# Two evacuations moved ahead of a convolution's taps on VectorE, and one small copy put first on ScalarE

## The chip, the cores and the metric

The kernel runs as one program on the 8 cores of a Trainium2 chip. Each core takes 128 prompt positions as its own (with all positions before them as context) and one sampled sequence. The cores exchange nothing; each one reads its inputs from HBM and writes its own part of the outputs. The metric is the device time in microseconds (us) of the slowest core. Engines are named as in the profile: PE (TensorE matmul), DVE (VectorE), ACT (ScalarE), POOL (GpSimd), SP (the engine that issues most DMAs).

## The reference, cut to what matters

The layer is one decoder step with two head groups side by side. Cut to the part where the change lies:

```python
h = rms_norm(x, norm_mix)
proj = h @ w_in                     # FoX q,k,v,f and GDN q,k,v,a,b,z in one projection
qkv = concat([gq, gk, gv])          # the gated delta (GDN) group, 4 heads of 128
qkv_c = silu(causal_depthwise_conv(qkv, width 4))
cq, ck, cv = split(qkv_c)           # cq, ck are l2-normalised per head
o = gated_delta_chunked(cq, ck, cv, g, beta)
x = x + concat(fox_out, o) @ w_out
x = x + (silu(dwconv3(h2 @ W_gate) + b) * (h2 @ W_up)) @ w_down
```

All of it is float32. `h @ w_in` is done for all 1026 columns of a core (1024 positions, the sampled one, one of padding) in three groups of 342.

## The kernel before, in words

**Tiles of the projection.** `TILES` lists the 128-column units of `w_in` in the order in which PE takes them: gk0, gv0, gq0, gk1, gq1, gv1, gq2, gk2, gq3, gv2 and so on. The unit's place in the list is `u`: u=3 is the second GDN key head (gk1), u=4 a query head (gq1), u=5 the second GDN value head (gv1), u=6 gq2, u=7 the third key head (gk2). Units of keys and values are wide: each has three groups g = 0, 1, 2 of 342 columns. Units of queries and gates have one group of 134 columns.

**How PE computes a wide group.** `project` (L661) splits weights and activations in a high and a low part and issues three matmuls for each of 8 slices of the contraction (L193 to L195): 24 matmuls for one group, all into one PSUM bank. The high part of the weights, `w_hi`, is made by ACT (`split`, L1199), the low part, `w_lo`, by POOL (L563). A narrow unit is one set of 8 float32 matmuls (L681), which the profile counts as 16.

**PSUM banks.** After the first seven results (`PROJ_AT`, L101), the projections rotate through four banks (`proj_bank`, L115). A new group waits at L664 until DVE has taken the result that lay in its bank four places before (`proj_before`, L120): the semaphore `proj_out` counts DVE's evacuations in their order. The group (7, 0), the first of gk2, uses the bank that (5, 0), the first of gv1, has filled; between them lie (5, 1), (5, 2) and (6, 0).

**Evacuation and convolution.** `conv_out(u, n, g)` (L1528) waits for the matmuls of the group (`proj_done`) and for the token scale of its columns (`rstd_ready`), multiplies the bank by `rstd` and puts the product into one of two `ext` buffers (`ext[:, n % 2]`). For the third group it takes two instructions (340 columns and 1). `context` (L1539) puts the last few columns in place and reports `ext_ready`. Then ACT does the first tap of the width-4 convolution (`first_tap`, L1268, reports `tap_done`), and DVE the other three (`taps`, L1548: three passes over 1028 columns at L1553, the last of which reports `conv_done`). ACT then applies SiLU (L1321) and, for keys, squares (L1326, `k_squared`); PE sums the squares (`key_sums`, L708, matmuls at L713); ACT turns the sums into factors (`key_rstd`, L1294, with `Ln` at L1229 and `Exp` at L1232); DVE scales the head (L1696).

**What sets the order.** Each engine's program is written out by hand in one loop over `TILES` and runs strictly in that order. On DVE (L1671 to L1734) a unit's own evacuations stand before its taps. The table `out_early` (L1672) names units whose evacuations were done before the loop comes to them: unit 1 whole, and unit 3 whole, at L1684 to L1687, in front of the taps of unit 1. For u=3 DVE does in this order: `context`, the evacuation of u=4 (`delta_own_out`), `taps` of gk1, `gate_columns` (L1610, small copies), the scaling of the first key head (L1696). Then it comes to u=5 and its three evacuations. On PE (L776 to L819) `key_sums(0)` stands behind (5, 0), `turn_gates` (L716, matmuls from L719) behind (5, 1), and `key_sums(1)` behind (7, 0); it waits for `k_squared` of gk1 and for `small_raw` of `gate_columns`.

**The start.** ACT issues the DMA of `params`, waits for it (L1235) and then for the first piece of `x` (`high_parts`, L1237), which it scales into `x_hi`. Before its first `ACTIVATE` ACT has to load a function table; that instruction is put in automatically, and before the change it stands behind the wait for the first piece of `x`. PE runs 38 warm-up matmuls (L768) and then waits for `w_lo` and `x_lo` of the first unit, which DVE makes from `w_hi` and `x_hi` (L1498, L1560). `rstd` is written for the first time much later, by `token_rstd` (L1219), also on ACT.

Of the kernel before, what the change touches and what calls it, by code (L numbers as in the profile page):

```python
# [28 lines left out]
NG = 3  # L29
# [186 lines left out]
def program(nc, t):  # L216
# [5 lines left out]
    def sb(name, shape, dt=F32, scope=None):  # L222
        return (scope or stack).enter_context(nc.sbuf_tensor(name, shape, dt))

    with stack:
# [10 lines left out]
        params = sb("params", [P, 3 * KC + 4])  # L236
# [39 lines left out]
        rstd = sb("rstd", [P, WIDE], scope=first)  # L276
# [113 lines left out]
        def rstd_made(h):  # L390
            return 2 * h + 2
# [63 lines left out]
        def gdn_channel(u):  # L455
            kind, h = TILES[u]
            return ("gq", "gk", "gv").index(kind) * GH + h
# [737 lines left out]
        def _(act):  # L1195
# [37 lines left out]

            act.dma_start(params[:], t["params"]).then_inc(S["params_in"], 16)
            act.wait_ge(S["params_in"], 16)  # L1235

            def high_parts(g, tiles=range(KC)):  # L1237
                for k in tiles:
                    for piece, (a, b) in enumerate(X_PIECES[g]):
                        if k == a:  # L1240
                            act.wait_ge(x_in_sem[g][piece], 16)
                    copy(x_hi[:, k, group(g)], x_in[g][:, k], norms[:, k, 0:1]).then_inc(S["x_hi_ready"], 1)
# [247 lines left out]
        def _(dve):  # L1490
# [20 lines left out]
            def evacuate(key, g, out, in_, cols, factor=None):  # L1511

                rows = out.shape[0]
                if factor is None:
                    return dve.tensor_tensor(out, in_, rstd[0:rows, cols], ALU.mult)  # L1515
                return dve.scalar_tensor_tensor(out=out, in0=in_, scalar=factor, in1=rstd[0:rows, cols], op0=ALU.mult, op1=ALU.mult)

            def source(key, g=0):
                r = PROJ_AT[key, g]
                dve.wait_ge(S["proj_done"], r + 1)  # L1520
                return ps[:, proj_bank(r)]
# [6 lines left out]
            def conv_out(u, n, g):  # L1528
                src, a = source(u, g), g * GRP
                dve.wait_ge(S["rstd_ready"], g + 1)  # L1530
                w = min(GRP, SEQ - a)
                if g == 0 and n >= 2:
                    dve.wait_ge(S["tap_done"], n - 1)
                ins = evacuate(u, g, ext[:, n % 2, CTX + a:CTX + a + w], src[:, 0:w], slice(a, a + w))
                if w < GRP:
                    ins = evacuate(u, g, ext[:, n % 2, EXT - 1:EXT], src[:, w:w + 1], slice(SEQ, SEQ + 1))
                ins.then_inc(S["proj_out"], 1)

            def context(u, n):  # L1539
                ch, e = gdn_channel(u), ext[:, n % 2]  # L1540
                if n == 0:
                    dve.wait_ge(S["conv_in"], 48)
                dve.tensor_copy(e[:, CTX + SEQ:EXT - 1], gconv[:, ch, TAPS:])
                dve.drain()
                dve.tensor_copy(g_tail[:, ch, 0:CTX], e[:, SEQ:SEQ + CTX])
                dve.tensor_copy(g_tail[:, ch, CTX:], e[:, EXT - CTX:EXT]).then_inc(S["ext_ready"], 1)

            def taps(u, n, dst):  # L1548
                dve.wait_ge(S["tap_done"], n + 1)
                for i in range(1, TAPS):  # L1550
                    if i > 1:
                        dve.drain()
                    ins = dve.scalar_tensor_tensor(out=dst, in0=ext[:, n % 2, i:i + CONV], scalar=gconv[:, gdn_channel(u), i:i + 1], in1=dst,  # L1553
                                                   op0=ALU.mult, op1=ALU.add)
                ins.then_inc(S["conv_done"], 1)
# [67 lines left out]
            def query_taps(heads):  # L1623
                dve.wait_ge(S["q_tap"], 1)
                for i in range(1, TAPS):
                    dve.drain()
                    for h in heads:
                        ins = dve.scalar_tensor_tensor(out=q_gdn[:, h], in0=q_ext[:, h, i:i + QCONV], scalar=gconv[:, h, i:i + 1], in1=q_gdn[:, h],
                                                       op0=ALU.mult, op1=ALU.add)
                ins.then_inc(S["q_conv"], 1)  # L1630
# [38 lines left out]
                ins.then_inc(a_dve[s].sem, 1)  # L1669

            n = 1  # L1671
            out_early = {1: NG, 3: NG}  # L1672
            for u, (kind, h) in enumerate(TILES):
                if kind in ("gk", "gv"):
                    if u:
                        for g in range(out_early.get(u, 0), NG):
                            conv_out(u, n, g)
                            if (kind, h) == ("gv", 2) and g < 2:
                                query_taps(range(2 * g, 2 * g + 2))
                        context(u, n)  # L1680
                        if u + 1 in OWN_UNITS:
                            delta_own_out(u + 1)
                        if u == 1:
                            conv_out(3, 2, 0)  # L1684
                            gate_logs()
                            conv_out(3, 2, 1)
                            conv_out(3, 2, 2)  # L1687
                        taps(u, n, (k_gdn if kind == "gk" else v_gdn)[h])
                        if u == 1:
                            gate_rows()  # L1690
                        if (kind, h) == ("gk", 1):
                            gate_columns()
                        n += 1
                    for head in SUMS_AFTER.get((kind, h), ()):
                        dve.wait_ge(S["k_rstd"], rstd_made(head))
                        dve.tensor_tensor(k_gdn[head], k_gdn[head], sq_k, ALU.mult).then_inc(S["k_scaled"], 1)  # L1696
                    if (kind, h) == ("gv", 1):
                        dve.wait_ge(S["small_exp"], 1)
                        dve.scalar_tensor_tensor(out=small[:, KB], in0=small[:, BETA], scalar=-1.0, in1=small[:, EG], op0=ALU.mult, op1=ALU.mult).then_inc(S["small_ready"], 1)
                if kind == "gz" and TILES[u - 1][0] == "fk":  # L1700
                    delta_own_out(u)
                if kind == "fq":
                    evacuate(u, 0, q_fox[:, h], source(u)[:, 0:OWNC], own, SCALE).then_inc(S["proj_out"], 1)
                if (kind, h) == ("gk", 3):
                    dve.wait_ge(S["forget_lo"], 1)
                    dve.scalar_tensor_tensor(out=forget, in0=forget_hi.bitcast(F32), scalar=const("takes_hi")[0:2 * FH], in1=forget_lo,
                                             op0=ALU.mult, op1=ALU.add).then_inc(S["forget_ready"], 1)
                if (kind, h) == ("gk", 3):
                    dve.wait_ge(S["forget_hi"], 3)
                    dve.tensor_tensor(decay_lo, gates[R_A:R_B], decay_round.bitcast(F32), ALU.subtract).then_inc(S["forget_ready"], 1)  # L1710
                if (kind, h) == ("fv", 2):
                    dve.wait_ge(S["q_rows_zero"], 1)
                    for head in range(FH):
                        rows, j = slice(head % 2 * FD, (head % 2 + 1) * FD), head // 2
                        ins = dve.tensor_copy(q_rows[rows, j, head % 2 * HALO:(head % 2 + 1) * HALO], q_fox[rows, j, CTX:CTX + HALO])
                    ins.then_inc(S["q_rows_ready"], 1)
                if kind == "fk":
                    dve.drain()
                    for g in range(NG):
                        wide_out(u, g, k_fox[:, h])  # L1720
                        if g == 0:
                            exponent(h)
                        if g == 1:
                            product(h)
                    if h == FT4 - 1:
                        dve.wait_ge(S["q_rstd"], rstd_made(0))
                        dve.tensor_tensor(q_gdn.rearrange("p h n -> p (h n)"), q_gdn.rearrange("p h n -> p (h n)"), sq_q, ALU.mult).then_inc(S["q_scaled"], 1)
                if kind == "fv":
                    dve.wait_ge(S["tap_done"], 2 * GH)
                    if h >= 2:  # L1730
                        dve.wait_ge(S["vf_ready"], h - 1)
                    for g in range(NG):
                        wide_out(u, g, ext[:, h % 2])
                    dve.drain().then_inc(S["vf_out"], 1)  # L1734
# [361 lines left out]
```

## Time and profile before

| what | value |
|---|---|
| median of 3 runs | 494.69 us (494.28 to 495.05) |
| the profiled execution's own time | 495.89 us |
| its span on the slowest core (core 0) | 494.1 us |
| spans of the 8 cores | 489.7 to 494.1 us |
| mean granted TensorE clock, core 0 | 0.983 |
| PE busy | 473.3 us, 96% of the span |
| DVE, ACT, POOL busy | 258.1, 197.1, 113.4 us |

The span runs from the first to the last instruction of the core; the 1.8 us between it and the execution's own time lie around it. All rows are from core 0 unless another core is named. A granted clock of 1.00 is 2.4 GHz, and 0.50 would be 1.2 GHz through a whole stretch. In a timeline a row that ends in a bracket says how long the engine was idle before it and who ended that.

### The profile page before, as it was taken

How to read it: one execution, taken by the hardware profiler on the slowest of the kernel's cores; microseconds unless marked ns; L12 is line 12 of the kernel's file. 1: busy time of each engine (PE TensorE's matmuls, PEld its weight loads, DVE VectorE, ACT ScalarE, POOL GpSimd, SP SyncE). 2: the span in 40 equal slices, each digit the busy share in tenths (PEclk: the TensorE clock that was granted, in tenths of full speed). 3: DMA queues.
4: the chain of work that ended last, by engine and by line, in shares of the span. 5: the costliest groups of instructions: out<-in, count | busy, mean ns of one | idle time of the engine just before them, and what ended most of it. 6: DMA issues, size and time to landing. Idle time of an engine off the chain costs nothing.

```text
span 494.1 us, 9676 instructions; the slowest of 8 cores (489.7 to 494.1 us)
## 1 busy us (share of the span) xinstructions
PE 473.3 (96%) x3911; PEld 448.1 (91%) x3911; DVE 258.1 (52%) x628; ACT 197.1 (40%) x348; POOL 113.4 (23%) x165
## 2 busy tenths in 40 slices
PE   7999997999999999999999999899999999999994
PEld 7888986999989999999996688888999999999994
DVE  3778889557786223212313668466447666662002
ACT  4897984646696342101104645433132110002101
POOL 1002203034244211167876170000020000000000
PEclk9899998999999999999998999899999999999998
DMA  7981212022220242220016400349589999896701
GB/s 191 320 237 44 66 65 85 1 86 86 86 85 2 86 114 100 29 101 2 1 47 108 171 3 23 153 146 321 176 306 304 329 299 288 293 298 226 260 1 43
DMA packets 29196, 68.96 MB, mean 140 GB/s; under 512 B 11240, under 2 KB 13680, under 8 KB 28768
## 3 DMA queue, kind: packets, MB, share of 16 engines
q1 hardware_dynamic: 28400, 63.84, 41.3%
q0 software_dynamic: 320, 4.23, 2.3%
q8 instruction: 31, 0.51, 0.4%
q10 hardware_dynamic: 432, 0.28, 0.2%
q14 instruction: 13, 0.11, 0.1%
HBM read 65.62 MB, written 2.72 MB: 138 GB/s over the span
## 4 chain that ended last, share of the span: by engine, by line
PE 85%; ACT 5%; DVE 3%; DMA 2%; issue 1%; DVEq 1%; ACTq 1%; POOL 1%; SPq 0%
PE ps L1167 16%; PE ps L193 11%; PE ps L194 11%; PE ps L195 11%; PE ps L1186 8%; PE ps L681 3%; PE ps L1100 2%; PE ps L1119 2%; DMA k_fox<-in_x 2%; PE ps L1134 2%; PE ps L884 2%; PE ps L899 2%; PE ps L713 1%; PE ps L918 1%; PE ps L759 1%
## 5 line engine op out<-in xcount | busy, mean ns | idle before, releaser
L193 PE MATMUL ps<-x_hi,w_hi 128*128 128x342 f32 x384 | 127.7, 333 | 7.1 <-DVE ext L1515 3.5
L194 PE MATMUL ps<-x_lo,w_hi 128*128 128x342 f32 x384 | 123.9, 323 | 0.0
L195 PE MATMUL ps<-x_hi,w_lo 128*128 128x342 f32 x384 | 123.7, 322 | 0.0
L193 PEld LDWEIGHTS ps<-x_hi,w_hi 128*128 128x128 f32 x384 | 73.3, 191 | 10.5 <-DVE ext L1515 3.7
L1167 PE MATMUL ps<-h_ffn,dense_ring 128*128 128x131 f32 (+1 forms) x704 | 79.4, 275 | 0.0
L1167 PEld LDWEIGHTS ps<-h_ffn,dense_ring 128*128 128x128 f32 x704 | 79.2, 191 | 0.0
L194 PEld LDWEIGHTS ps<-x_lo,w_hi 128*128 128x128 f32 x384 | 73.4, 191 | 0.6
L195 PEld LDWEIGHTS ps<-x_hi,w_lo 128*128 128x128 f32 x384 | 73.4, 191 | 0.0
L563 POOL TENSOR_TENSOR w_lo<-ring,w_hi 128x1024 fp32r<-128x1024 f32 x14 | 35.2, 2515 | 156.5 <-ACT w_hi L1197 156.5
L1553 DVE SCALAR_TENSOR_TENSOR kv_gdn<-ext,gconv,kv_gdn 128x1028 f32<-128x1028 f32 x24 | 42.3, 1761 | 10.0 <-ACT kv_gdn L1197 8.8
L1186 PE MATMUL ps<-f_act,dense_ring 128*128 128x129 f32 x352 | 40.0, 274 | 0.0
L1186 PEld LDWEIGHTS ps<-f_act,dense_ring 128*128 128x128 f32 x352 | 39.6, 191 | 0.0
L1515 DVE TENSOR_TENSOR ext<-ps,rstd 128x342 f32<-128x342 f32 (+2 forms) x44 | 17.9, 442 | 40.1 <-PE ps L195 38.2
L1197 ACT ACTIVATE w_hi<-ring 128x1024 fp32r<-128x1024 f32 (+1 forms) x17 | 17.0, 1002 | 47.8 <-PE ps L195 47.1
L1477 ACT ACTIVATE f_conv<-f_conv 128x131 f32<-128x131 f32 x22 | 6.9, 313 | 67.2 <-DVE f_conv L1977 67.2
L681 PE MATMUL ps<-v_fox,ring 128*128 128x134 f32 x192 | 24.0, 277 | 0.0
L1515 DVE TENSOR_TENSOR k_fox<-ps,rstd 128x342 f32<-128x342 f32 (+2 forms) x20 | 7.6, 396 | 31.2 <-PE ps L195 29.3
L681 PEld LDWEIGHTS ps<-v_fox,ring 128*128 128x128 f32 x192 | 23.2, 189 | 0.4 <-issue 0.3
L1990 DVE TENSOR_TENSOR x_mid<-x_mid,ps 128x129 f32<-128x129 f32 x8 | 2.3, 290 | 36.9 <-PE ps L1186 36.9
L655 POOL COPY f_tail<-f_ext 128x2 f32<-128x2 f32 x22 | 4.1, 186 | 69.4 <-DVE f_ext L1972 69.4
L1977 DVE SCALAR_TENSOR_TENSOR f_conv<-f_ext,fconv,f_conv 128x131 f32<-128x131 f32 x44 | 15.6, 356 | 3.4 <-issue 0.2
L1934 DVE SCALAR_TENSOR_TENSOR state<-state,small,ps 128x128 f32<-128x128 f32 x32 | 9.8, 344 | 13.4 <-PE ps L1134 13.3
(318 smaller groups left out, 746.1 us busy)
## 6 DMA issues: line engine op xcount, KB each, us to landing
dense_ring<-in_units SPq DMA_DIRECT2D x70, 512.0 KB, 6.0
ring<-in_units SPq DMA_DIRECT2D x31, 512.0 KB, 5.0
k_fox<-in_x SPq DMA_DIRECT2D x4, 342.0 KB, 7.7
v_fox<-in_x SPq DMA_DIRECT2D x2, 684.0 KB, 13.9
owned<-in_x SPq DMA_DIRECT2D x1, 1368.0 KB, 17.8
consts<-in_consts SPq DMA_DIRECT2D x1, 588.5 KB, 12.7
v_fox<-in_x_own SPq DMA_DIRECT2D x1, 536.0 KB, 21.7
probs<-in_x_own SPq DMA_DIRECT2D x1, 524.0 KB, 18.4
```

The lines of the kernel that those rows point to most:

```text
L193: pe.matmul(out, w_hi, a_hi, start=first, stop=False)
L194: pe.matmul(out, w_hi, a_lo, start=False, stop=False)
L195: return pe.matmul(out, w_lo, a_hi, start=False, stop=last)
L563: pool.tensor_tensor(w_lo[:, wi % 2], slot(WIDE_UNITS[wi]), w_hi[:, wi % 2].bitcast(F32), ALU.subtract).then_inc(S["w_lo_ready"], 1)
L681: mm = pe.matmul(out[:, 0:OWNC], slot(key)[:, k], h_own[:, k], start=k == 0, stop=k == KC - 1)
L884: pe.matmul(ps[:, 2 * s + hf], q_fox[rows, p, own_queries], k_fox[rows, p, keys], start=hf == 0, stop=False, skip_group_check=hf == 1)
L1167: mm = pe.matmul(ps[:, 2 * (f % 2) + y, 0:cols.stop - cols.start], slot(u)[:, k], h_ffn[:, k, cols], start=k == 0, stop=k == KC - 1)
L1186: mm = pe.matmul(ps[:, 5 + n % 2, 0:OUTC], slot(U_DOWN + i // KC)[:, i % KC], f_act[:, f], start=f == 0, stop=f == FT - 1)
L1197: return act.activation(out, in_, ACT.Copy, scale=scale)
L1515: return dve.tensor_tensor(out, in_, rstd[0:rows, cols], ALU.mult)
L1553: ins = dve.scalar_tensor_tensor(out=dst, in0=ext[:, n % 2, i:i + CONV], scalar=gconv[:, gdn_channel(u), i:i + 1], in1=dst, op0=ALU.mult, ...
L1977: ins = dve.scalar_tensor_tensor(out=y, in0=e[:, i:i + FCONV], scalar=fconv[:, f, i:i + 1], in1=y, op0=ALU.mult, op1=ALU.add)
```

## The change

One copy of a single column is put ahead of `high_parts` on ACT: `rstd[:, 0:1]` gets `params[:, 0:1]`, a value that `token_rstd` overwrites later. And the first two evacuations of u=5 (gv1, n=3) are issued on DVE at u=3, between the evacuation of u=4 and the taps of gk1; `out_early` makes the loop start with the third one when it comes to u=5.

```diff
             act.dma_start(params[:], t["params"]).then_inc(S["params_in"], 16)
             act.wait_ge(S["params_in"], 16)
+            copy(rstd[:, 0:1], params[:, 0:1])
...
-            out_early = {1: NG, 3: NG}
+            out_early = {1: NG, 3: NG, 5: 2}
...
                             conv_out(3, 2, 1)
                             conv_out(3, 2, 2)
+                        if u == 3:
+                            conv_out(5, 3, 0)
+                            conv_out(5, 3, 1)
                         taps(u, n, (k_gdn if kind == "gk" else v_gdn)[h])
```

In the changed kernel line numbers are one higher from the copy on, and four higher behind the new `if`. PE, POOL and SP have the same instructions in the same order.

On DVE, at u=3, before: the evacuation of u=4 into `q_ext` (which lies in `k_fox`) with its small copies, then the three passes of gk1's taps (L1553), then `gate_columns`.

```order
L1515 TENSOR_TENSOR k_fox<-ps,rstd 128x1
L1641 COPY k_fox<-gconv 128x3
L1643 COPY g_tail<-k_fox 128x3
L1644 COPY g_tail<-k_fox 128x3
L1553 SCALAR_TENSOR_TENSOR kv_gdn<-ext,gconv,kv_gdn 128x1028 x3
L1614 COPY small<-ps 128x4x4
```

And the same place on DVE in the changed kernel:

```order
L1516 TENSOR_TENSOR k_fox<-ps,rstd 128x1
L1642 COPY k_fox<-gconv 128x3
L1644 COPY g_tail<-k_fox 128x3
L1645 COPY g_tail<-k_fox 128x3
L1516 TENSOR_TENSOR ext<-ps,rstd 128x342 x2
L1554 SCALAR_TENSOR_TENSOR kv_gdn<-ext,gconv,kv_gdn 128x1028 x3
L1615 COPY small<-ps 128x4x4
```

The two evacuations of gv1, `ext<-ps,rstd 128x342 x2`, now stand ahead of the three passes.

On DVE, where the loop comes to u=5, before: the last small operation of `gate_columns`, the scaling of the first key head (L1696), the four instructions of gv1's three evacuations, and the first copy of `context`.

```order
L1621 TENSOR_TENSOR small<-small 128x32
L1696 TENSOR_TENSOR kv_gdn<-kv_gdn,k_fox 128x1028
L1515 TENSOR_TENSOR ext<-ps,rstd 128x342 x2
L1515 TENSOR_TENSOR ext<-ps,rstd 128x340
L1515 TENSOR_TENSOR ext<-ps,rstd 128x1
L1543 COPY ext<-gconv 128x3
```

And in the changed kernel:

```order
L1622 TENSOR_TENSOR small<-small 128x32
L1700 TENSOR_TENSOR kv_gdn<-kv_gdn,k_fox 128x1028
L1516 TENSOR_TENSOR ext<-ps,rstd 128x340
L1516 TENSOR_TENSOR ext<-ps,rstd 128x1
L1544 COPY ext<-gconv 128x3
```

Only the third evacuation (340 columns and 1) is left there.

On ACT, at the start, as a difference (before to changed kernel): the DMA of `params`, the table load, and what comes first behind it.

```order
 L1234 DMA params<-in_params 128x28
 L1197 ACT_TABLE_LOAD
+L1197 ACTIVATE rstd<-params 128x1
 L1197 ACTIVATE x_hi<-k_fox,params 128x342 x2
 L1197 ACTIVATE w_hi<-ring 128x512
```

The table load now stands in front of the new copy, which has only the wait for `params` ahead of it, and no longer behind the wait for `x`.

## Rows read from the trace of the kernel before

**Rows 1.** The page: its head and part 4, the chain by engine

```profile
span 494.1 us, 9676 instructions; the slowest of 8 cores (489.7 to 494.1 us)
...
PE 85%; ACT 5%; DVE 3%; DMA 2%; issue 1%; DVEq 1%; ACTq 1%; POOL 1%; SPq 0%
```

**Rows 2.** PE's waits, longest first: line, releaser, total us, times, longest

```profile
PE ps L193 <- DVE ext L1515: 3.5, 1, 3.5
PE ps L193 <- DVE x_lo L1498: 2.1, 1, 2.1
```

**Rows 3.** Timeline of PE: start us, us, line, out<-in, count, idle before

```profile
69.26 0.85 PE L719 MATMUL ps<-consts,gates 96*128 96x96 f32 x8 [0.41 <-DVEq L1608]
...
71.27 0.40 PE L193 MATMUL ps<-x_hi,w_hi 128*128 128x342 f32 x1
...
75.12 2.00 PE L681 MATMUL ps<-v_fox,ring 128*128 128x134 f32 x16
80.66 0.43 PE L193 MATMUL ps<-x_hi,w_hi 128*128 128x342 f32 x1 [3.54 <-DVE ext L1515]
...
86.06 1.90 PE L713 MATMUL ps<-k_fox,consts 128*128 128x343 f32 x6
...
96.19 2.00 PE L681 MATMUL ps<-v_fox,ring 128*128 128x134 f32 x16
```

**Rows 4.** Timeline of DVE from 70 to 96 us

```profile
70.18 0.16 DVE L1644 COPY g_tail<-k_fox 128x3 f32<-128x3 f32 x1
72.15 5.99 DVE L1553 SCALAR_TENSOR_TENSOR kv_gdn<-ext,gconv,kv_gdn 128x1028 f32<-128x1028 f32 x3 [1.82 <-ACT kv_gdn L1197]
...
78.96 1.22 DVE L1696 TENSOR_TENSOR kv_gdn<-kv_gdn,k_fox 128x1028 f32<-128x1028 f32 x1
80.10 1.41 DVE L1515 TENSOR_TENSOR ext<-ps,rstd 128x342 f32<-128x342 f32 x4
...
92.85 0.93 DVE L1515 TENSOR_TENSOR ext<-ps,rstd 128x342 f32<-128x342 f32 x2
95.52 0.58 DVE L1515 TENSOR_TENSOR ext<-ps,rstd 128x340 f32<-128x340 f32 x2 [1.74 <-PE ps L195]
```

**Rows 5.** PE by stretch: length, busy (count), granted clock, DMA share, GB/s

```profile
81.00:86.30 5.30, 5.30 (x25) 0.68 0.15 61
...
220.00:345.00 125.00, 120.43 (x1250) 0.97 0.31 93
...
371.00:447.00 76.00, 76.00 (x680) 1.00 0.95 300
```

**Rows 6.** Timeline of POOL, the weights' low part of unit 7

```profile
73.15 2.54 POOL L563 TENSOR_TENSOR w_lo<-ring,w_hi 128x1024 fp32r<-128x1024 f32 x1 [13.93 <-ACT w_hi L1197]
```

**Rows 7.** Timeline of ACT from 80 to 89 us

```profile
80.27 1.06 ACT L1326 ACTIVATE k_fox<-kv_gdn 128x1028 f32<-128x1028 f32 x1 [1.04 <-DVE kv_gdn L1696]
81.99 1.15 ACT L1197 ACTIVATE kv_gdn<-ext,gconv 128x1028 f32<-128x1028 f32 x1 [0.66 <-DVE g_tail L1546]
...
84.11 1.28 ACT L1229 ACT_TABLE_LOAD   x1
87.99 1.15 ACT L1229 ACTIVATE k_fox<-ps 128x343 f32<-128x343 f32 x3 [2.60 <-PE ps L713]
```

**Rows 8.** Timeline of DVE at the start

```profile
3.18 0.43 DVE L1493 TENSOR_TENSOR wg_parts<-k_fox,params 128x256 f32<-128x256 f32 x1 [3.18 <-DMA params<-in_params]
```

**Rows 9.** Timeline of ACT at the start

```profile
4.99 1.28 ACT L1197 ACT_TABLE_LOAD   x1 [4.99 <-DMA k_fox<-in_x]
6.29 1.05 ACT L1197 ACTIVATE x_hi<-k_fox,params 128x342 fp32r<-128x342 f32 x2
...
11.91 1.05 ACT L1197 ACTIVATE x_hi<-k_fox,params 128x342 fp32r<-128x342 f32 x2 [1.04 <-DMA k_fox<-in_x]
```

**Rows 10.** Timeline of PE at the start

```profile
0.94 7.07 PE L769 MATMUL ps<-q_rows 128*64 128x64 f32 x76 [0.94 <-POOL q_rows L557]
...
13.16 0.65 PE L193 MATMUL ps<-x_hi,w_hi 128*128 128x342 f32 x1 [2.08 <-DVE x_lo L1498]
```

## The prediction

> **What bounds the kernel now.** I read the page first: of the chain that ended last, PE holds 85% [rows 1], so what counts is time in which PE stands still or runs slowly. The second view is PE's waits. Their longest one is a single stop of 3.5 us at L193, released by DVE's write of `ext` at L1515; the next is 2.1 us, for `x_lo`, at the start [rows 2]. What the change moves stands ahead of these two on DVE and on ACT. The third view is PE's timeline around the long stop: the query unit u=6 begins at 75.12 us and lasts 2.00, so PE runs dry at 77.12, and the first matmul of (7, 0) begins at 80.66 after 3.54 us idle [rows 3]. On DVE's timeline one sees why: at 72.15 DVE starts the three taps of gk1 (5.99 us), then come the small copies, the scaling of the first key head at 78.96, and only at 80.10 the evacuations of gv1, which free the bank that (7, 0) needs [rows 4]. The results had long been there: (5, 0) and (5, 1) stand ahead of `turn_gates`, whose first matmul starts at 69.26 after 0.41 us idle, so both were complete by 68.85 [rows 3]. And in front of the taps DVE sat idle for 1.82 us, waiting for ACT's first tap [rows 4]. Last, the stretches: behind the stop, from 81.0 to 86.3 us, the granted clock is 0.68, that is, part of it ran at 1.2 instead of 2.4 GHz [rows 5]. So the stop costs more than its 3.54 us.
>
> **The change on DVE, step by step.** Two evacuations of 342 columns take 0.93 us, by the row at 92.85 [rows 4]. Moved ahead of gk1's taps, they start when DVE is free, at 70.18 + 0.16 = 70.34, and end by 71.3; what they wait for is met: the matmuls by 68.85, the scales because DVE has used them for units 1 and 3 before, and the `ext` buffer was released by the taps of unit 1, earlier in DVE's own order. The taps start at 72.15 as before, since they wait for ACT, so the two cost nothing; their cover is the idle time of 1.82 us, with 0.9 us to spare. Were that cover gone, the taps and all that hangs on them would come up to 0.93 us later.
>
> With the bank free at about 70.8, what holds (7, 0) next is its weights: POOL's low part is complete at 73.15 + 2.54 = 75.69 [rows 6], before PE has ended u=6. So (7, 0) follows u=6 directly. A wide group at the full clock takes 3.85 us (from 71.27 to 75.12, the group (5, 2)); after the stop (7, 0) took 86.06 − 80.66 = 5.40 us [rows 3]. Matmuls overlap a little at a change of lines, so (7, 0) runs from about 77.0 to 80.8.
>
> Then `key_sums(1)` is late next. It waits for ACT's square of gk1, which starts at 80.27 and lasts 1.06, to 81.33 [rows 7]; that one waits for the scaling on DVE at 78.96, which the change does not touch. So PE stops once more, for about 0.6 us, and the sums start at 81.4 instead of 86.06 [rows 3]: 4.66 us earlier. Of these 3.54 are the stop, 1.55 the low clock (5.40 − 3.85), less 0.4 to 0.6 for the new small stop. That stop is a sixth of the one behind which the clock fell [rows 3, 5], so I take the clock as staying at 2.4 GHz.
>
> Does the rest follow? ACT's work behind the square is the first tap of gv1, the weights' high part, a table load and the `Ln` of the sums: 84.11 − 81.99 = 2.12 us for the first two and 1.28 for the load [rows 7]. The tap can start at 81.33 instead of 81.99, because `context` comes 1.41 − 0.58 = 0.83 us earlier on DVE [rows 4]; so `Ln` starts at about 81.33 + 2.12 + 1.28 = 84.7 instead of 87.99, and no longer waits for PE (the sums end at 83.2). It gains 3.3 us. With it the scaling of gk1 and the evacuations of (7, 0) and (7, 1) go from 92.85 to about 89.6 [rows 4]. That is less than PE gains, but PE needs the bank of (7, 0) only for (9, 0), behind the unit u=8, which ends at 96.19 + 2.00 = 98.19 now [rows 3] and at 93.5 then: 3.3 us of slack. The third evacuation of gk2 was released by PE, after 1.74 us of DVE's idle time [rows 4], so it moves with PE. From there on every engine is led by PE, and the gain stays at about 4.65 us.
>
> At the end it would be lost if the weights of the dense layers came no faster. From 371 to 447 us the DMAs are busy to 0.95, at 300 GB/s, but PE is busy in 76.00 of 76.00 us [rows 5], and no wait for weights is among PE's two longest [rows 2]. Those DMAs are issued when PE frees a slot or reaches a step, so they move as PE does.
>
> **The change on ACT.** The table load takes 1.28 us and stands between the first piece of `x` (landed at 4.99) and the first `x_hi` at 6.29 [rows 9]. With the copy ahead it can start once `params` are there, at about 3.2 us [rows 8], and is over at 4.5, the copy by about 4.7; the first `x_hi` starts at 4.99. The gain on this instruction is 1.28 us, and this is the most that the whole part can bring. On the path it buys little: the warm-up holds PE until 0.94 + 7.07 = 8.01, and later PE waits for the third piece of `x`, which lands at 11.91 whatever ACT did before; (0, 0) goes on at 13.16 [rows 9, 10]. So this part is worth nothing on core 0. Below, it is bounded by a clock that falls once more, as after the long stop: 1.55 us lost. Between −1.28 and +1.55 I take 0, as the row at 11.91 is the one that PE waits for.
>
> The Trainium skill (ScalarE: Activation LUTs, section "What ACT_TABLE_LOAD costs") has a load of 1283 ns with another 1380 ns of drain, 2.66 us for a switch; by it the load would end at 5.9, and the first `x_hi` would gain 0.3 us instead of 1.28, which leaves the sum at 0 as well and the bound above smaller. The trace agrees with the 1.28, and shows no such drain: `x_hi` starts 1.30 us after the load does [rows 9].
>
> **The sum.** 494.1 of span and 1.8 around it make the profiled 495.89 us; less 4.65 that is 491.2. The profiled run lies 1.2 us above the median of 494.69; from the median, 490.0 us, and that is the forecast, 0.9% faster.
>
> **The rivals.**
>
> *The start pays too.* If PE's first stops get shorter with the first `x_hi`, up to 1.28 us comes on top of the 4.65: 490.0 − 1.28, some 488.8 us. For it: the eight spans differ by 4.4 us [rows 1], so on another core an earlier piece may decide. Against: on core 0, the slowest, it is the third piece.
>
> *The clock takes some back.* On core 0 the clock is 0.97 from 220 to 345 us [rows 5], which is 125 × 0.03, about 3.7 us of lost clock. All this work comes 4.65 us earlier, and a slow spell can arise or vanish there; one as long as that behind the stop costs 1.55 us: 491.6 us. The same time results if the clock falls at 77 us in spite of the short stop.
>
> *The weights bound the end.* If the DMAs could not deliver earlier, the gain would be given back before 447 us: 494.7 us. The share of 0.95 speaks for it; PE's full busy time against it [rows 5].
>
> *Slower: DVE is held in front of the taps.* The moved evacuations stand in DVE's queue ahead of gk1's taps, `gate_columns` and the scaling, for which `key_sums(1)` waits. If (5, 1) came late, all of these would be late by as much. From 71.2 us on each us of delay costs one; at 76 the gain is used up. If (5, 1) ended only behind u=6, at 77.12, the taps would start at 77.6 instead of 72.15; 5.45 us later, less the gain of 4.65, that is 495.5 us. The row at 69.26 is against it by 2.3 us [rows 3].
>
> *The change does not do what it says*: the load could stay behind `x`. That part counts as 0 in the sum, so the time would be the same 490.0 us, and its chance is in the forecast's.
>
> **How the numbers follow.** The forecast, gains between 4.0 and 5.4 us, has 0.65; the start 0.12 (488.8); the clock 0.15 (491.6); the weights 0.05 (494.7); slower 0.03 (495.5). The likeliest case alone reaches from 489.3 to 490.7. The range takes in the first three cases: upward one slow spell and the runs' own spread of 0.4 us, 490.0 + 1.55 + 0.4 = 492.0; downward the start, half of a vanished spell and the same spread, 490.0 − 1.28 − 0.75 − 0.4 = 487.6 us. About 0.2%, 1 us, is what a measurement of this kernel can tell from no change. Faster by more than that is 0.65 + 0.12 + 0.15 = 0.92, within it 0.05, slower 0.03.
>
> **What would show it.** In the changed kernel's profile: DVE does two evacuations into `ext` at about 70.4 us (core 0) and the taps still start with ACT's first tap; PE's wait of 3.5 us for `ext` is gone, and one of about 0.5 us for ACT at L713 is in its place; the stretch behind 77 us has a granted clock near 1.00; `key_sums(1)` starts 4.7 us earlier against u=6's end, and the dense layers do too. The table load starts at about 3.2 us, while PE still stops for the third piece of `x`. I am wrong if the dense layers start less than 3.5 us earlier, or if a PE wait on DVE of over 1 us shows up between 81 and 140 us.

## The result and the profile after

The changed kernel takes 490.99 us (median of 6 runs) where the kernel before takes 494.67 on the same chip: a ratio of 0.9925, with a 95% interval of 0.9911 to 0.9940. That is 3.7 us faster, by the medians and by the means (490.90 against 494.61); the forecast was 4.65, to 490.0 us. (Of several kernels some runs were disturbed as a whole, by 4% and more, of the changed one 1 of 6; the medians here and below count them, the ratios, intervals and means leave them out.) The profiled execution took 490.66 us. The page of its slowest core, head and chain by engine:

```profile
span 488.9 us, 9676 instructions; the slowest of 8 cores (485.1 to 488.9 us)
...
PE 84%; ACT 5%; DVE 4%; DMA 2%; issue 1%; ACTq 1%; DVEq 1%; POOL 1%; SPq 1%
```

PE leads as before [rows 1]. PE's waits on core 0, longest first (line, releaser, total us, times, longest):

```profile
PE ps L193 <- DVE x_lo L1499: 3.0, 2, 2.3
PE ps L981 <- ACT zb L1197: 1.1, 2, 0.7
PE ps L899 <- DVE kq_own L1751: 1.0, 1, 1.0
```

The 3.5 us for `ext`, the longest of [rows 2], are gone. PE's timeline on core 0 around that place (start us, us, line, out<-in, count, idle before):

```profile
71.46 0.85 PE L719 MATMUL ps<-consts,gates 96*128 96x96 f32 x8 [0.39 <-DVEq L1609]
...
77.34 2.00 PE L681 MATMUL ps<-v_fox,ring 128*128 128x134 f32 x16
...
79.09 0.41 PE L193 MATMUL ps<-x_hi,w_hi 128*128 128x342 f32 x1
...
83.71 1.97 PE L713 MATMUL ps<-k_fox,consts 128*128 128x343 f32 x6 [0.61 <-ACT k_fox L1327]
```

In this execution core 0 is 2.22 us late already when u=6 starts (77.34 instead of 75.12; "The copy's price" below shows why), so intervals are compared, not times of day. From the start of u=6 to `key_sums(1)` it was 86.06 − 75.12 = 10.94 us [rows 3]; now it is 83.71 − 77.34 = 6.37. DVE at the same place:

```profile
72.46 0.94 DVE L1516 TENSOR_TENSOR ext<-ps,rstd 128x342 f32<-128x342 f32 x2
74.38 5.99 DVE L1554 SCALAR_TENSOR_TENSOR kv_gdn<-ext,gconv,kv_gdn 128x1028 f32<-128x1028 f32 x3 [0.99 <-ACT kv_gdn L1197]
...
82.33 0.57 DVE L1516 TENSOR_TENSOR ext<-ps,rstd 128x340 f32<-128x340 f32 x2
...
91.80 0.93 DVE L1516 TENSOR_TENSOR ext<-ps,rstd 128x342 f32<-128x342 f32 x2
93.25 0.58 DVE L1516 TENSOR_TENSOR ext<-ps,rstd 128x340 f32<-128x340 f32 x2 [0.52 <-PE ps L195]
```

The two evacuations stand ahead of the taps, and the taps still wait for ACT's first tap, 0.99 us instead of 1.82 [rows 4]. ACT behind its square of gk1:

```profile
82.50 1.06 ACT L1327 ACTIVATE k_fox<-kv_gdn 128x1028 f32<-128x1028 f32 x1 [1.04 <-DVE kv_gdn L1700]
...
85.58 1.28 ACT L1229 ACT_TABLE_LOAD   x1
86.87 1.15 ACT L1229 ACTIVATE k_fox<-ps 128x343 f32<-128x343 f32 x3
```

`Ln` has no wait for PE any more [rows 7]. And the clock on core 0 by stretch (length, PE busy and count, granted clock, DMA share, GB/s):

```profile
77.00:82.30 5.30, 5.30 (x40) 1.00 0.37 115
...
365.00:447.00 82.00, 82.00 (x733) 1.00 0.93 295
```

The 0.68 behind the long stop [rows 5] is 1.00 now, 2.4 GHz all through, and the dense layers still keep PE busy without a gap.

**Where the gain is, and where it is not.** The same three marks on PE, as means of the eight cores of the profiled executions:

| mean over 8 cores, us | before | after | earlier by |
|---|---|---|---|
| start of u=2 (L681) | 42.39 | 42.66 | −0.27 |
| second key sums (L713) | 84.79 | 80.48 | 4.31 |
| first dense matmul (L1167) | 363.35 | 359.98 | 3.37 |
| end of the span | 491.26 | 487.20 | 4.06 |

Up to the key sums the change brings what was worked out, 4.58 us against u=2. Between the key sums and the dense layers 0.94 us are lost again: that stretch took 278.56 us in the mean and takes 279.50. It is not a little more on each core. It takes 278.3 us on three cores of the changed kernel (278.2 on seven of the kernel before), 279.5 to 279.7 on three and 281.1 on two. The difference lies behind two short stops of PE, at L899 and at L1119. Core 1, two rows of its PE timeline:

```profile
259.41 1.06 PE L899 MATMUL ps<-consts,probs 128*128 128x128 f32 x8 [1.02 <-DVE kq_own L1751]
...
308.86 1.16 PE L1119 MATMUL ps<-kv_gdn,inv_t 128*128 128x128 f32 x8 [0.68 <-ACT inv_t L1197]
```

and two stretches of it with the granted clock:

```profile
255.00:268.00 13.00, 11.18 (x82) 1.00 0.60 126
305.00:318.00 13.00, 11.91 (x127) 1.00 0.07 16
```

And core 2 of the same execution, in the same two views:

```profile
259.38 1.60 PE L899 MATMUL ps<-consts,probs 128*128 128x128 f32 x8 [1.02 <-DVE kq_own L1751]
...
310.43 1.64 PE L1119 MATMUL ps<-kv_gdn,inv_t 128*128 128x128 f32 x8 [0.68 <-ACT inv_t L1197]
```

```profile
255.00:268.00 13.00, 11.18 (x70) 0.87 0.71 92
305.00:318.00 13.00, 11.92 (x139) 0.87 0.24 92
```

The stops are the same, 1.02 and 0.68 us, and the first comes 0.03 us apart on the two cores. On core 1 the clock stays at 2.4 GHz; on core 2 part of the stretch behind each stop runs at 1.2 GHz, the eight matmuls take 1.60 instead of 1.06 us, and the core is 2.8 us longer on its way to the dense layers (281.08 against 278.32). I call this a slow spell; one costs 1.1 to 1.5 us in all that follows. Before, only core 0, the slowest, had any, two of them. So core 0 gained 4.57 at the key sums and 2.80 by two vanished spells, less 2.22 at the start: 5.15 us to the dense layers. Five other cores were 3.9 to 5.6 us earlier at the key sums and lost 1.3 to 2.9 of it to new spells.

### The profile page after: what moved, and what is told of

Same layout as the page of the kernel before. It is cut to its first block, busy times and chain, and to the rows that moved or that the text cites. A ratio compares the mean times of both kernels' runs of the same rounds, so it can differ in the third digit from the quotient of the medians.

```text
span 488.9 us, 9676 instructions; the slowest of 8 cores (485.1 to 488.9 us)
## 1 busy us (share of the span) xinstructions
PE 470.6 (96%) x3911; PEld 444.3 (91%) x3911; DVE 257.9 (53%) x628; ACT 197.1 (40%) x349; POOL 112.8 (23%) x165
## 4 chain that ended last, share of the span: by engine, by line
PE 84%; ACT 5%; DVE 4%; DMA 2%; issue 1%; ACTq 1%; DVEq 1%; POOL 1%; SPq 1%
PE ps L1167 16%; PE ps L193 11%; PE ps L194 10%; PE ps L195 10%; PE ps L1186 8%; PE ps L681 3%; PE ps L1100 2%; DMA k_fox<-in_x 2%; PE ps L1119 2%; PE ps L884 2%; PE ps L1134 2%; PE ps L713 2%; PE ps L759 1%; PE ps L918 1%; PE ps L899 1%
## 5 line engine op out<-in xcount | busy, mean ns | idle before, releaser
L1167 PE MATMUL ps<-h_ffn,dense_ring 128*128 128x131 f32 (+1 forms) x704 | 79.4, 275 | 0.0
L1167 PEld LDWEIGHTS ps<-h_ffn,dense_ring 128*128 128x128 f32 x704 | 79.2, 191 | 0.0
L681 PE MATMUL ps<-v_fox,ring 128*128 128x134 f32 x192 | 24.0, 277 | 0.0
L681 PEld LDWEIGHTS ps<-v_fox,ring 128*128 128x128 f32 x192 | 23.3, 189 | 0.3
L576 POOL TENSOR_TENSOR owned<-owned,block_part 128x30 f32<-128x30 f32 (+14 forms) x30 | 15.6, 518 | 4.6 <-issue 0.5
```

The source lines that it names most:

```text
L576: ins = pool.tensor_tensor(blocks[:, 0:j, j + 1:], blocks[:, 0:j, j + 1:], part, ALU.subtract)
L681: mm = pe.matmul(out[:, 0:OWNC], slot(key)[:, k], h_own[:, k], start=k == 0, stop=k == KC - 1)
L1167: mm = pe.matmul(ps[:, 2 * (f % 2) + y, 0:cols.stop - cols.start], slot(u)[:, k], h_ffn[:, k, cols], start=k == 0, stop=k == KC - 1)
```

## The experiments

The theory: the two evacuations alone make the gain, 4.57 us on every core; the copy is worth nothing; slow spells behind the two short stops take part of the gain back. The rivals: the copy has a share in the gain, or a price; one evacuation would do; the third could have been moved as well; the spells have nothing to do with the stops.

### The parts by themselves

`e1_evac` is the changed kernel without the copy, `e2_copy` has the copy alone.

```diff
-            copy(rstd[:, 0:1], params[:, 0:1])
```

> The two evacuations ahead of gk1's taps, without the copy on ScalarE. Theory (the evacuations carry the whole change; part of their gain is taken back by spells of low clock behind two short stops between 258 and 311 us): from the start of u=6 to key_sums(1) 6.4 us as in the changed kernel (10.9 before), ratio to before 0.9925, 491.0 us. The table load stands behind the first piece of x again. Rival (the copy pays part): above 492 us. Second rival (the copy costs, and 4.6 us is what the evacuations alone give): 490.0 us, ratio 0.9905.

Measured: 489.36 us against 493.49 for the kernel before, ratio 0.9921 (0.9902 to 0.9941). From u=6 to the key sums 6.36 to 6.57 us on all cores.

```diff
-            out_early = {1: NG, 3: NG, 5: 2}
+            out_early = {1: NG, 3: NG}
...
-                        if u == 3:
-                            conv_out(5, 3, 0)
-                            conv_out(5, 3, 1)
```

> The copy on ScalarE alone, the evacuations as before. Theory: the table load starts at about 1.2 us, the first matmul of some cores comes up to 1.4 us earlier, but the later pieces of x decide; ratio 1.000, between 0.998 and 1.002, 494.7 us. Rival (the start pays): up to 1.28 us, 493.4 us, ratio 0.9975. Rival (a stop more at the start and with it the low clock): 495.5 us or more.

Measured: 494.50 us, ratio 1.0016 (1.0000 to 1.0031), and PE's long stop stands as before, here on core 7:

```profile
81.97 0.65 PE L193 MATMUL ps<-x_hi,w_hi 128*128 128x342 f32 x1 [3.59 <-DVE ext L1516]
```

So the whole gain is that of the evacuations. Whether the copy costs something is taken up below.

`e3_one` moves (5, 0) alone, `e4_three` all three groups.

```diff
-            out_early = {1: NG, 3: NG, 5: 2}
+            out_early = {1: NG, 3: NG, 5: 1}
...
-                            conv_out(5, 3, 1)
```

> The copy, and only the first evacuation of gv1 ahead of gk1's taps (the second stays at u=5). Theory: (7, 0) needs only the first one, and the second comes on VectorE at about 80.5 us, 2.5 us before (7, 1) needs its bank: from u=6 to key_sums(1) 6.4 us, no new wait, 491.0 us as the changed kernel, ratio 0.9925. Rival (the second is needed too): a wait of TensorE for ext in front of (7, 1), over 491.7 us.

Measured: 490.01 us, ratio 0.9937 (0.9916 to 0.9959), 6.36 to 6.41 us from u=6 to the key sums on every core. One evacuation is enough: it frees the one bank that (7, 0) waits for.

```diff
-            out_early = {1: NG, 3: NG, 5: 2}
+            out_early = {1: NG, 3: NG, 5: 3}
...
+                            conv_out(5, 3, 2)
```

> The copy, and all three evacuations of gv1 ahead of gk1's taps. (5, 2) ends on TensorE only at about 75.1 us, so VectorE is held in front of the taps. Theory (each us in front of the taps costs one): the taps start about 3.5 us later, from u=6 to key_sums(1) 9.9 us against 6.4 in the changed kernel and 10.9 before, and the stop in front of key_sums(1) of about 4 us brings the low clock back for 1.5 us: 494.5 to 496 us, ratio 0.999 to 1.003, no gain left. Rival (VectorE's queue has the room): 491 us.

Measured: 492.59 us, ratio 0.9986 (0.9964 to 1.0008): most of the gain is gone. This is the rival "DVE is held in front of the taps", brought about. Expected were 494.5 to 496 us; the rows show why it costs less. DVE on core 1, where the third evacuation waits for PE and the taps behind it:

```profile
71.57 0.93 DVE L1516 TENSOR_TENSOR ext<-ps,rstd 128x342 f32<-128x342 f32 x2
76.64 0.58 DVE L1516 TENSOR_TENSOR ext<-ps,rstd 128x340 f32<-128x340 f32 x2 [4.13 <-PE ps L195]
77.13 4.00 DVE L1554 SCALAR_TENSOR_TENSOR kv_gdn<-ext,gconv,kv_gdn 128x1028 f32<-128x1028 f32 x3
```

and PE there:

```profile
76.44 2.00 PE L681 MATMUL ps<-v_fox,ring 128*128 128x134 f32 x16
...
84.47 3.48 PE L713 MATMUL ps<-k_fox,consts 128*128 128x343 f32 x6 [2.27 <-ACT k_fox L1327]
```

Against u=6 the taps start 77.13 − 76.44 = 0.69 us after it; in the changed kernel they start 2.96 us ahead of it. So they are 3.65 us late, but the key sums come 8.03 us after the start of u=6, only 1.66 later than 6.37. The rest is in the taps: 4.00 instead of 5.99 us. In the changed kernel the second pass of the three is the long one, on DVE:

```profile
75.75 3.26 DVE L1554 SCALAR_TENSOR_TENSOR kv_gdn<-ext,gconv,kv_gdn 128x1028 f32<-128x1028 f32 x1
```

while POOL makes the low part of the weights:

```profile
75.38 2.54 POOL L563 TENSOR_TENSOR w_lo<-ring,w_hi 128x1024 fp32r<-128x1024 f32 x1 [13.95 <-ACT w_hi L1197]
```

In `e4_three` that POOL instruction ends at 74.47 + 2.39 = 76.86, before the taps begin, and the second pass takes 1.29 us. So nearly 2 us of the taps were time in which DVE stood behind POOL. The Trainium skill (SBUF — State Buffer, section "SBUF: two separate sides") has DVE and GpSimd share a pair of ports, which an operation of DVE with two SBUF inputs and a GpSimd operation that reads SBUF hold in turn, each for its whole instruction. The trace agrees: the pass begins 0.37 us after POOL's instruction, which then has 2.17 us to go, and lasts 1.97 us longer than alone. The time is 492.59 − 490.01 = 2.6 us above that of `e3_one`, more than this 1.66: on four of the eight cores the longer stop of 2.3 us is followed by a low clock (the sums at L713 take 2.59 to 3.51 us instead of 1.97), and two cores run slow again later on, at L899 and L1119.

### The copy's price

> The changed kernel once more, beside the same without the copy. Theory A (the gain is 4.6 us at the second key sums on every core, and low-clock spells of 1.3 to 1.5 us behind the two short stops of PE, at L899 and L1119, take some of it back on part of the cores): ratio 0.992 to 0.993 to the kernel before, as measured first. Theory B (the copy costs 0.5 to 1 us at the start by itself): 0.5 to 1 us slower than the kernel without the copy in this same call. Theory C (the copy is worth nothing): the two medians within 0.6 us of each other.

> The two moved evacuations without the copy on ScalarE, beside the changed kernel on the same chip. Theory B (the copy costs): 0.5 to 1 us faster than the changed kernel, and u=6 starts about 0.7 us earlier in the mean of the eight cores. Theory C (the copy is worth nothing): within 0.6 us of the changed kernel, and the start of u=6 varies from core to core by as much as between the two kernels. The table load stands behind the first piece of x again (start at 5 to 6 us) under both.

Measured on one chip: 490.32 us with the copy, ratio 0.9922 (0.9905 to 0.9938), and 488.90 without it, 0.9901 (0.9883 to 0.9919). The mean of all cores' spans over the runs is 486.39 with the copy and 485.54 without it, 490.35 before. By this pair the copy would cost 0.85 us. `e2_copy` against before says 0.41 by the same mean. But the third pair, `e8_copy` and `e8_all` below, says −0.02. In the time itself, which is that of the slowest core, the three pairs give 1.25, 0.68 and 0.24 us (means of the runs). What the copy does at the start is plain. Core 3 with it, on ACT and on PE:

```profile
1.18 1.28 ACT L1197 ACT_TABLE_LOAD   x1 [1.18 <-PEq L2074]
...
5.76 1.05 ACT L1197 ACTIVATE x_hi<-k_fox,params 128x342 fp32r<-128x342 f32 x2 [1.81 <-DMA k_fox<-in_x]
...
8.21 0.39 PE L193 MATMUL ps<-x_hi,w_hi 128*128 128x342 f32 x1 [0.17 <-DVE w_lo L1561]
12.19 0.42 PE L193 MATMUL ps<-x_hi,w_hi 128*128 128x342 f32 x1 [1.85 <-DVE x_lo L1499]
```

And core 3 without it:

```profile
5.96 1.28 ACT L1197 ACT_TABLE_LOAD   x1 [5.96 <-DMA k_fox<-in_x]
7.25 1.05 ACT L1197 ACTIVATE x_hi<-k_fox,params 128x342 fp32r<-128x342 f32 x2
...
9.70 0.40 PE L193 MATMUL ps<-x_hi,w_hi 128*128 128x342 f32 x1 [2.61 <-DVE w_lo L1560]
```

With the copy PE starts 1.49 us earlier, and then stops for 1.85 us for the later pieces of `x`, which come when they come. u=2 starts at 42.76 with it and 42.24 without. The start of u=2 varies from core to core by far more, 41.0 to 45.7 us with the copy and 40.9 to 45.1 without. So the copy gains nothing.

Where a price could come from shows in the clock at the start. PE on core 0 of the changed kernel from 10 to 24 us (columns as in the stretches above):

```profile
10.00:24.00 14.00, 11.47 (x57) 0.76 0.97 315
```

and on core 0 of the kernel before:

```profile
10.00:24.00 14.00, 11.92 (x68) 0.88 0.97 315
```

The difference of 0.12 over 14 us is 1.7 of the 2.2 us by which that core is late; the rest is that PE goes on behind the third piece of `x` at 13.65 instead of 13.16 [rows 10]. Of the 72 cores with the copy in the profiled executions six have 0.76 in this stretch, and they start u=2 at 43.9 to 45.7 us. The other 66, like all 40 cores without the copy, have 0.88 or 1.00; they start u=2 at 42.34 us in the mean, those without the copy at 42.29. Five of the six are the slowest core of their execution, the sixth the second slowest, so they bear on the time. Six of 72 against none of 40 may still be chance: that the copy brings these slow starts is not shown, and its price stays open.

### What is late next: the scaling

`e5_scale` moves one evacuation, and the scaling of the first key head beside it (`SUMS_AFTER` names the scalings that stand behind a unit's taps; the first head's entry goes).

```diff
-SUMS_AFTER = {("gk", 1): (0,)} | {("gv", h): (h,) for h in range(1, GH)}
+SUMS_AFTER = {("gv", h): (h,) for h in range(1, GH)}
...
-            out_early = {1: NG, 3: NG, 5: 2}
+            out_early = {1: NG, 3: NG, 5: 1}
...
-                            conv_out(5, 3, 1)
+                            dve.wait_ge(S["k_rstd"], rstd_made(0))
+                            dve.tensor_tensor(k_gdn[0], k_gdn[0], sq_k, ALU.mult).then_inc(S["k_scaled"], 1)
```

> Changed kernel with one moved evacuation, (5, 0), and with the scaling of the first key head moved ahead of gk1's taps as well. VectorE has 1.82 us of idle time there, the two take 0.47 + 1.22 = 1.69 us. Theory A (what the idle time covers costs nothing, and the scaling is what ScalarE's square of gk1 waits for next): the taps start with ScalarE's first tap as before, the square starts about 1.2 us earlier, the stop of 0.6 us in front of the second key sums goes, and the interval from the start of u=6 to these sums falls from 6.37 to 5.8 us; the time is 0.6 us below the changed kernel's. Rival D (the idle time is too short, as the scaling waits for the factors of the first key head): the taps start late by up to 1.7 us, the stop of 0.6 us stays or grows, and the time is the changed kernel's or 0.5 us above.

Measured: 488.90 us, ratio 0.9887 (0.9869 to 0.9906). On DVE, core 0:

```profile
67.97 0.51 DVE L1516 TENSOR_TENSOR ext<-ps,rstd 128x342 f32<-128x342 f32 x1
68.40 1.22 DVE L1692 TENSOR_TENSOR kv_gdn<-kv_gdn,k_fox 128x1028 f32<-128x1028 f32 x1
69.88 5.99 DVE L1554 SCALAR_TENSOR_TENSOR kv_gdn<-ext,gconv,kv_gdn 128x1028 f32<-128x1028 f32 x3 [0.26 <-ACT kv_gdn L1197]
```

and on PE:

```profile
72.83 2.00 PE L681 MATMUL ps<-v_fox,ring 128*128 128x134 f32 x16
78.43 1.90 PE L713 MATMUL ps<-k_fox,consts 128*128 128x343 f32 x6
```

The taps still wait 0.26 us for ACT, so the idle time of 1.82 us holds both. The stop ahead of the key sums is gone, and the interval is 5.60 us instead of 6.37. The time is 1.4 us below the changed kernel's 490.32 on the same chip; the interval explains 0.77 of it.

### The slow spells

`e7_swap` is the changed kernel with two neighbours on PE exchanged, so that DVE reads the own products while PE still has work.

```diff
-            turn_values(FT4 - 1, 6)
             pe.wait_ge(S["vf_ready"], FT4 - 1)
             own_products()
+            turn_values(FT4 - 1, 6)
             turn_probs(0)
```

> Changed kernel with one exchange on PE later on: the products of the own queries with the keys (L844, L845, 1.9 us) go ahead of the last turning of values (L737, 1.09 us), so that VectorE's reading of these products has cover. Theory A (spells of low clock follow the short stop at L899): that stop falls from 1.02 us to 0.2 or 0.3 us, L899 comes 0.7 us earlier, no core has a low-clock spell behind it any more, and the interval from the second key sums to the first dense matmul is 277.5 us on cores without a spell at L1119 and 279 with one, never 280 or more; time 0.7 to 1.5 us below the changed kernel's. Rival E (the spells come with the place or the work and not with the stop): the stop goes, but 2 to 4 of 8 cores still show a stretch at a granted clock of 0.66 to 0.7 between 259 and 266 us; time 0.7 us below at most.

Measured: 488.89 us, ratio 0.9894 (0.9877 to 0.9910). Core 2, both places:

```profile
258.20 1.06 PE L899 MATMUL ps<-consts,probs 128*128 128x128 f32 x8 [0.29 <-DVE kq_own L1751]
...
307.65 2.08 PE L1119 MATMUL ps<-kv_gdn,inv_t 128*128 128x128 f32 x8 [0.68 <-ACT inv_t L1197]
```

The stop at L899 is down to 0.29 us, and no core has a spell behind it. Behind L1119, which was not touched, five of eight have one. The time is 1.4 us below the changed kernel's on the same chip. The interval from the key sums to the dense layers is 277.6 us without and 278.7 to 278.9 with a spell, as expected.

`e9_fill` fills the stop at L1119 with work that nobody needs:

```diff
+            row_need(row_dve, "keys3")
+            for _ in range(3):
+                pe.matmul(ps[:, 4, 0:P], ident, ident, start=True, stop=True)
             pe.wait_ge(x_out, 3 * GH)
             pe.wait_ge(S["state_zero"], 1)
```

> The kernel with the exchange on PE (e7_swap) plus three products of a unit matrix with itself (some 0.25 us each, their result is read by nobody) in PE's stop of 0.68 us ahead of L1119. They save nothing themselves. Theory A (the low-clock spells behind L1119 follow the short stop): no core has a spell there any more, the first L1119 row lasts 1.06 to 1.2 us on all eight cores, the interval from the second key sums to the first dense matmul is 277.6 to 277.8 us on every core instead of 278.7 to 278.9 on five of eight; the mean of the cores' spans falls by about 0.8 us, the time by 0.5 to 1.2 us below e7_swap's. Rival E (they come with the work at that place, whatever stands ahead): two to five cores still show 278.7 us or more, and the time is that of e7_swap or up to 0.1 us above.

Measured: 487.95 us, ratio 0.9879 (0.9860 to 0.9898). PE on core 5 (L1119 is L1122 here, the filling is L1106):

```profile
308.28 1.14 PE L981 MATMUL ps<-inv_t,zb 64*64 64x64 f32 x16 [0.40 <-ACT zb L1200]
309.35 0.94 PE L1106 MATMUL ps<-consts 128*128 128x128 f32 x6
310.12 1.14 PE L1122 MATMUL ps<-kv_gdn,inv_t 128*128 128x128 f32 x8
```

The stop is gone, the row lasts 1.14 us on all eight cores, and all eight take 277.6 to 277.7 us from the key sums to the dense layers. L1122 starts 49.47 us after L899 on core 1, against 49.44 for L1119 in `e7_swap` without a spell, so nothing is gained but the spells. The time against `e7_swap`, across two chips, is 0.9 us less by the medians, but the two ratios' intervals overlap. The mean of the cores' spans, each against the kernel before on its own chip, falls by 5.64 us here and by 5.09 in `e7_swap`: 0.55 us more, where 0.8 was expected. What decides is the stretch from the key sums to the dense layers on each core. Cores of the profiled executions with a spell, of eight each:

| kernel | behind L899 | behind L1119 |
|---|---|---|
| before, `e2_copy` | 1, 0 | 1, 0 |
| changed, `after_again`, `e1_evac`, `e1_again`, `e3_one`, `e4_three`, `e5_scale` | 2, 0, 1, 0, 0, 2, 1 | 5, 3, 3, 0, 2, 2, 4 |
| stop at L899 reduced: `e7_swap`, `e8_all`, `e8_copy` | 0, 0, 0 | 5, 2, 4 |
| stop at L899 reduced, at L1119 filled: `e9_fill`, `e10_fill` | 0, 0 | 0, 0 |

Behind L1119 that is none of 16 cores with the stop filled against 31 of 96 with it, and 11 of 24 in the three kernels in the third row: there the spells go with the stop. Behind L899 it is none of 40 against 7 of 72, which points the same way but is weaker. The length of a stop alone does not decide: behind the new stop of some 0.6 us ahead of the key sums, nearly as long as that at L1119, none of the 56 cores of seven kernels has a spell. And the two places are not independent: each of the seven cores with a spell behind L899 has one behind L1119 too.

### All together

`e8_all` is `e5_scale` with the exchange of `e7_swap` and without the copy; `e8_copy` is the same with the copy; `e10_fill` is `e8_all` with the filling of `e9_fill`.

> One moved evacuation, the moved scaling of the first key head and the exchange on PE, without the copy on ScalarE. Additive: interval from u=6 to the second key sums 5.6 us (as in e5_scale), 277.6 us from there to the first dense matmul on cores without a spell behind L1119 (as in e7_swap). Against the changed kernel 0.8 + 0.7 us, and 0.4 to 0.85 us if the copy costs (theory B): some 488.0 us where the kernel before takes 494.2, ratio 0.987 to 0.989. If the copy is worth nothing (theory C), the same time as the same kernel with the copy, within 0.5 us.

> The same as e8_all with the copy on ScalarE, the third pair for the copy's price. Theory B: mean of the cores' spans 0.4 to 0.85 us above e8_all's, median 0.4 to 1.4 us above. Theory C: both within 0.5 us, and what the pairs before showed was the spread of the slowest core.

> e8_all plus the three filling products ahead of L1119. Theory A: 5.6 us from u=6 to the second key sums and 277.6 to 277.8 us from there on, on all eight cores; about 487.2 us where the kernel before takes 494.2, ratio 0.985 to 0.987, the fastest of all. Rival E: the time of e8_all.

Measured, with 494.39 us before: `e8_all` 488.09, ratio 0.9869 (0.9852 to 0.9885); `e8_copy` 488.41, 0.9865 (0.9848 to 0.9881); `e10_fill` 487.63, 0.9865 (0.9848 to 0.9881). In `e10_fill` all cores need 5.6 us from u=6 to the key sums and 277.5 to 277.7 from there to the dense layers, and the mean of the cores' spans is 484.55 us, against 485.01 in `e8_all` and 490.78 before. It beats the kernel before by 6.8 us, and its interval lies wholly below the changed kernel's (0.9905 to 0.9938). Between `e8_all` and `e10_fill` the times alone don't tell a difference.

## Why the prediction came out as it did

- **The evacuations fit into DVE's idle time: held.** 0.94 us at 72.46, and the taps waited for ACT's first tap as before; `e5_scale` shows how much more the gap holds.
- **(7, 0) follows u=6 at the full clock: held.** It starts 1.75 us after u=6 does, without a gap, with a granted clock of 1.00 behind it.
- **A new stop of about 0.6 us for ACT's square: held**, 0.61 us. The interval from u=6 to the key sums fell by 4.57 us; the forecast moved the sums by 4.66.
- **`Ln` at 84.7, the evacuations of (7, 0) at about 89.6: held.** Less the 2.22 us by which core 0 is late, they start at 84.65 and 89.58; PE does not wait for them.
- **"The gain stays at about 4.65 us": mis-sized.** In the mean 4.31 us are left at the key sums and 3.37 at the first dense matmul; the time fell by 3.7, less than the 4.0 to 5.4 of the likeliest case. The step that failed is that behind the key sums everything follows PE rigidly. It does in work and waits, but not in clock: 0.94 us went to slow spells behind two stops that were there before and are no longer than before. This is the rival "the clock takes some back", which had 0.15 and the price of 1.55 us for each spell; measured are 1.1 to 1.5. It was weighed by one core, where two spells went (worth 2.80 us, not the 3.7 that were read from the stretch), and not by the eight, of which five got new ones. The mark that was set, dense layers at least 3.5 us earlier, is met on core 0 (5.15) and just missed in the mean. Where no core has a spell in the profile (`e1_again`), the mean span over its runs is 4.81 us below that of before, though no trace shows whether its other runs had any.
- **The weights don't bound the end: held.** PE is busy in 82.00 of 82.00 us from 365 us on.
- **The table load: no gain, as was said, but wrong in place.** It was to wait for `params` and start at 3.2 us. On ACT of core 0 it starts at once, and only the copy waits:

```profile
1.18 1.28 ACT L1197 ACT_TABLE_LOAD   x1 [1.18 <-PEq L2074]
4.09 0.20 ACT L1197 ACTIVATE rstd<-params 128x1 f32<-128x1 f32 x1 [1.63 <-DMA params<-in_params]
...
12.41 1.05 ACT L1197 ACTIVATE x_hi<-k_fox,params 128x342 fp32r<-128x342 f32 x2 [1.22 <-DMA k_fox<-in_x]
```

  PE waits for the piece at 12.41 whatever came before, as was said. The copy alone changed the time by a ratio of 1.0016, with an interval of 1.0000 to 1.0031 that just reaches no change. The bound that was set below, a clock that falls once more at the start for 1.55 us, is what core 0 shows, with 1.7 us. The 2.66 us that the Trainium skill (ScalarE: Activation LUTs, section "What ACT_TABLE_LOAD costs") has for a load with its drain don't show here either: from the load at 85.58 to the `Ln` at 86.87 it is 1.29 us.
- **The slower rival, "each us of delay costs one": the price was wrong.** `e4_three` brought the delay about: 3.65 us of it cost 1.66, as the taps then no longer stood behind POOL.

What stays open: why spells are more frequent in the kernels with the earlier key sums (30 of 80 cores behind an uncovered stop at L1119, against 1 of 16 with the key sums as before), what besides a stop it takes for one, whether the copy brings the slow starts of a few cores, and why the mean gain grows again from 3.37 to 4.06 us between the first dense matmul and the end.

## What to carry to other kernels

When a result waits in a bank only because its evacuation stands behind a long operation in a queue written by hand, look for idle time ahead of that operation that is long enough: what fitted there cost nothing here, and one evacuation more, whose input was not ready, took back most of the gain. A short stop can be dearer on PE than it looks: behind the 0.68 us at L1119 the clock fell on 31 of 96 cores, at a cost of 1.1 to 1.5 us each, more than the stop itself; behind a stop of some 0.6 us elsewhere it fell on none of 56. Which stops do this is read from the granted clock of all cores; giving PE other work ahead of them took the spells away. And a change timed by the slowest of eight cores is read on all eight: the one core that the page shows may have lost a disturbance that five others have got.

## What was not expected of the hardware

- Two stops of the same length at the same place, 0.03 us apart in time, left the granted clock at 1.00 on core 1 and at 0.87 over 13 us on core 2. With 0.29 us instead of 1.02 ahead of L899 no spell was seen behind it on 40 cores, against 7 of 72.
- A pass of 1028 columns with two SBUF inputs on DVE took 3.26 us beside a POOL instruction and 1.29 us without one, so a later start of it can be cheaper than an earlier one.
